# The residual stays on the chip and starts the sum of expert rows in PSUM

## The edit

`h` is written into the space of `QT` instead of `S` and stays there until the sum begins; the store to DRAM and the load back are gone. `add_rows` begins each tile's sum with two products of the identity and `h`, which set the whole of `pAcc`, and all rows are added to that. `finish` copies `pAcc` instead of adding. The next tile's `QT` is loaded in slot 52, behind these products, instead of slot 40.

```diff
-        QT = carve(KC * P).rearrange("p (k n) -> p k n", k=KC)
+        QT_flat = carve(KC * P)
+        QT = QT_flat.rearrange("p (k n) -> p k n", k=KC)
+        h = QT_flat
...
                 sp.wait_ge(s_ready.sem, s_ready.at(t - 1, MAPS))
+                sp.wait_ge(h_added.sem, h_added.at(t - 1, 1))
                 sp.dma_start(QT, q_dram[t]).then_inc(qt_loaded.sem, 16)
...
-                    if ty >= 0 and r == LAG // 2 - 2:
-                        sp.wait_ge(u_used.sem, u_used.at(ty, PICKS))
-                        sp.wait_ge(h_stored.sem, h_stored.at(ty, 1))
-                        sp.dma_start(hn[:, ty % 2, :], rows(h_dram, ty)).then_inc(h_back.sem, 16)
...
-                    if tf is not None and tf + 1 < TILES and s == 40:
+                    if tf is not None and tf + 1 < TILES and s == ROWS_AT + LAG // 2 + 2:
                         load_qt(tf + 1)
-                    if tf is not None and s == 25:
-                        sp.wait_ge(h_ready.sem, h_ready.at(tf, 1))
-                        sp.dma_start(rows(h_dram, tf), S[:, 0, :]).then_inc(h_stored.sem, 16)
...
-                for c in range(PAIR):
-                    pe.wait_ge(v_loaded[(g + c) % RV], 16 * ((g + c) // RV + 1))
-                pe.wait_ge(sel_ready.sem, g + PAIR)
                 if p == 0 and t:
                     pe.wait_ge(y_ready.sem, y_ready.at(t - 1, 1))
                 elif p == 0:
                     bank_free(0, 30, ("acc", 0), ("acc", 1))
+                if p == 0:
+                    pe.wait_ge(h_ready.sem, h_ready.at(t, 1))
+                    for n in range(2):
+                        last = nc.tensor.matmul(pAcc[:, n, :], ident[:, :], h[:, n * COLS:(n + 1) * COLS],
+                                                start=True, stop=False, skip_group_check=True)
+                    last.then_inc(h_added.sem, 1)
+                for c in range(PAIR):
+                    pe.wait_ge(v_loaded[(g + c) % RV], 16 * ((g + c) // RV + 1))
+                pe.wait_ge(sel_ready.sem, g + PAIR)
                 for n in range(2):
                     for c in range(PAIR):
                         last = nc.tensor.matmul(pAcc[half_rows(c), n, :], sel[:, (g + c) % RD, :],
                                                 v_ring[:, (g + c) % RV, n * COLS:(n + 1) * COLS],
-                                                start=(p == 0), stop=(p == PICKS - PAIR), skip_group_check=True)
+                                                start=False, stop=(p == PICKS - PAIR), skip_group_check=True)
...
-                v.tensor_tensor(S[:, 0, :], pS_row, hn[:, t % 2, :], ALU.add).then_inc(h_ready.sem, 1)
+                v.tensor_tensor(h, pS_row, hn[:, t % 2, :], ALU.add).then_inc(h_ready.sem, 1)
...
-                if c == 0 and h == 0:
-                    dve.wait_ge(h_stored.sem, h_stored.at(t, 1))
...
-                dve.wait_ge(h_back.sem, h_back.at(t, 1))
-                v.tensor_tensor(row_, pAcc.rearrange("p b n -> p (b n)"), row_, ALU.add).then_inc(y_ready.sem, 1)
+                v.tensor_copy(row_, pAcc.rearrange("p b n -> p (b n)")).then_inc(y_ready.sem, 1)
```

More of the change, by code:

```diff
@@ L209, in hybrid_layer @@
         q_dram = nc.dram_tensor("q_scratch", [TILES, P, KC * P], F32, kind="Internal").ap()
-        h_dram = nc.dram_tensor("h_scratch", [SEQ, D], F32, kind="Internal").ap()
         ident = sb("ident", [P, P])
@@ L330, in hybrid_layer @@
         x2_loaded = signal("x2_loaded", 1, 16)
-        h_stored = signal("h_stored", 1, 16)
-        h_back = signal("h_back", 1, 16)
+        h_added = signal("h_added", 1)
         y_stored = signal("y_stored", 1, 16)
@@ L998, in front_early @@
                     e.wait_ge(h_ready.sem, h_ready.at(t, 1))
-                    e.activation(S[:, 1, :], S[:, 0, :], ACT.Square, scale=1.0 / math.sqrt(D), accum_out=ssq_h)\
+                    e.activation(S[:, 1, :], h, ACT.Square, scale=1.0 / math.sqrt(D), accum_out=ssq_h)\
                      .then_inc(h_summed.sem, 1)
@@ L1181, in norm_h @@
                 dve.wait_ge(gain_spread.sem, gain_spread.at(t, 1))
-                v.scalar_tensor_tensor(hn[:, t % 2, :], S[:, 0, :], rms_h, pT.rearrange("p b n -> p (b n)"),
+                v.scalar_tensor_tensor(hn[:, t % 2, :], h, rms_h, pT.rearrange("p b n -> p (b n)"),
                                        ALU.mult, ALU.mult).then_inc(hn_ready.sem, 1)
```

## What the kernel has to compute

```
h = h + jnp.concatenate([oa, ob], axis=-1) @ w_out[l]
hn = rms_norm(h, ffn_norm_g[l])
h = h + peer_layer(hn, w_peer_q[l], peer_sub_keys[l], peer_u[l], peer_v[l])

# peer_layer, for each position, with idx the 8 x 16 experts picked and gates their softmax
act = gelu(einsum('cd,chkd->chk', xc, u_table[ic])) * gc
out = einsum('chk,chkd->cd', act, v_table[ic])
```

## The kernel as it stood

| | |
|---|---|
| time, median of 3 | 3361.47 us (3356.12 to 3365.7) |
| the profiled execution: its time, its span | 3360.25 us, 3357.7 us |
| TensorE (PE), weight loads (PEld) busy | 2460.0 us (73%), 1237.6 us (37%) |
| VectorE (DVE) busy | 2139.5 us (64%) |
| ScalarE (ACT) busy | 840.3 us (25%) |
| GpSimd (POOL) busy | 2236.9 us (67%) |
| DMA | 1228.18 MB, mean 366 GB/s |
| rows gathered by GpSimd (queue q0) | 1073.87 MB, 83.4% of the 16 DMA engines' span |
| h_scratch: 8 stores, 8 loads | 512 KB each, median 6.9 and 10.8 us to landing |
| granted TensorE clock, mean | 0.855 of full |

### Profiler output for the unedited kernel

The page is one execution under the profiler, slowest core; times in us unless marked ns, Lnnn a source line. Parts: engine busy times, 40 slices in busy tenths (PEclk is TensorE's granted clock), DMA queues, the critical chain, the costliest instruction groups (busy, mean ns, idle before and its releaser), DMA issues.

```text
span 3357.7 us, 32832 instructions
## 1 busy us (share of the span) xinstructions
PE 2460.0 (73%) x10272; PEld 1237.6 (37%) x10272; DVE 2139.5 (64%) x5638; ACT 840.3 (25%) x2613; POOL 2236.9 (67%) x2052
## 2 busy tenths in 40 slices
PE   7877788777988658766786669766886669775566
PEld 6565444543545423332333314332433324331111
DVE  2278454875547755578566866588576866587442
ACT  4222323322323223211321114211331124111111
POOL 0016775657666567777777777767777777777775
PEclk9788899988999878987988879887998879887767
DMA  8378999989999999999999999999999999999998
GB/s 259 112 258 314 369 367 366 401 331 357 371 374 387 335 342 357 388 405 402 383 368 403 405 387 373 373 406 402 385 379 406 406 399 338 394 405 369 408 409 339
DMA packets 390972, 1228.18 MB, mean 366 GB/s; under 512 B 44176, under 2 KB 85136, under 8 KB 390800
## 3 DMA queue, kind: packets, MB, share of 16 engines
q0 software_dynamic: 294912, 1073.87, 83.4%
q1 hardware_dynamic: 91472, 151.82, 12.6%
q10 hardware_dynamic: 4416, 0.40, 0.1%
HBM read 1213.88 MB, written 12.06 MB: 365 GB/s over the span
## 4 chain that ended last, share of the span: by engine, by line
PE 40%; POOL 18%; issue 16%; DMA 16%; DVE 8%; ACT 2%; SPq 0%; DVEq 0%; POOLq 0%
PE psum L822 19%; DMA big<-in_peer_v,big 11%; POOL big L598 9%; POOL big L609 9%; PE psum L664 7%; PE psum L706 3%; PE psum L793 3%; DVE big L1292 3%; PE psum L739 3%; PE psum L760 2%; DMA big<-in_w_in 2%; DMA big<-in_peer_u,big 2%; PE psum L723 1%; DMA big<-h_scratch 1%; ACT big L920 0%
## 5 line engine op out<-in xcount | busy, mean ns | idle before, releaser
L822 PE MATMUL psum<-big 128*64 128x512 f32 x4096 | 1273.6, 751 | 773.5 <-issue 701.2
L598 POOL DMA_INDIRECT big<-in_peer_u,big x1024 | 1116.9, 1091 | 721.5 <-issue 277.2
L1292 DVE CUSTOM_DVE_ANT_0 big<-big 128x1024 f32<-128x1024 f32 x1024 | 1240.5, 1223 | 557.7 <-DMA big<-in_peer_u,big 550.7
L609 POOL DMA_INDIRECT big<-in_peer_v,big x1024 | 1119.8, 1094 | 386.4 <-issue 277.0
L822 PEld LDWEIGHTS psum<-big 128*64 128x64 f32 x4096 | 324.3, 159 | 1438.3 <-issue 1426.8
L965 ACT ACTIVATE big<-big 128x64 f32<-128x64 f32 x1024 | 295.6, 338 | 929.4 <-PE psum L822 929.1
L793 PEld LDWEIGHTS psum<-big 128*128 128x128 f32 x2048 | 251.8, 200 | 89.6 <-issue 77.7
L793 PE MATMUL psum<-big 128*128 128x128 f32 x2048 | 270.1, 287 | 8.9 <-ACT big L1017 8.9
L1128 DVE CUSTOM_DVE_ANT_0 big<-psum,big 128x128 f32<-128x128 f32 (+7 forms) x128 | 96.9, 757 | 242.0 <-PE psum L706 240.1
L664 PE MATMUL psum<-big 128*128 128x256 f32 x960 | 236.3, 399 | 18.7 <-DMA big<-in_w_in 18.7
L664 PEld LDWEIGHTS psum<-big 128*128 128x128 f32 x960 | 183.2, 197 | 110.9 <-issue 64.1
(11 more groups left out here) (122 smaller groups left out, 1800.9 us busy)
## 6 DMA issues: line engine op xcount, KB each, us to landing
big<-in_w_peer_q SPq DMA_DIRECT2D x128, 512.0 KB, 8.5
big<-in_w_in SPq DMA_DIRECT2D x24, 1024.0 KB, 12.0
big<-in_peer_u,big POOLq DMA_INDIRECT x1024, 7.1
big<-in_peer_v,big POOLq DMA_INDIRECT x1024, 7.2
big<-in_w_out SPq DMA_DIRECT2D x24, 512.0 KB, 6.8
big<-in_w_in SPq DMA_DIRECT2D x48, 256.0 KB, 11.3
V<-in_x SPq DMA_DIRECT2D x8, 512.0 KB, 14.7
big<-in_x SPq DMA_DIRECT2D x8, 512.0 KB, 8.8
```

Of the source, the lines that this page charges most:

```text
L598: nc.gpsimd.indirect_dma_start(out=u_ring[:, g % RU, :], out_offset=None, in_=peer_u, in_offset=bass.IndirectOffsetOnAxis(ap=idx[:, t % 2, ...
L609: nc.gpsimd.indirect_dma_start(out=v_ring[:, g % RV, :], out_offset=None, in_=peer_v, in_offset=bass.IndirectOffsetOnAxis(ap=idx_v[:, t % ...
L822: last = nc.tensor.matmul(pAcc[half_rows(c), n, :], sel[:, (g + c) % RD, :], v_ring[:, (g + c) % RV, n * COLS:(n + 1) * COLS], start=(p == ...
L1292: v.tensor_tensor_reduce(out=row_, in0=row_, in1=hn[:, t % 2, :], scale=1.0, scalar=0.0, op0=ALU.mult, op1=ALU.add, accum_out=dot[:, t % 2 ...
```

## Measured

New time over old: 0.9952, so close to no change.

The changed kernel takes 3345.07 us (median of 22 runs, 3320.29 to 3352.48), the kernel before 3357.90 us (22 runs). The ratio is 0.9952, with a 95% interval of 0.9935 to 0.9969, so the kernel became faster by 16 us (10 to 22); the two medians lie 13 us apart, inside that interval. Single runs of one kernel scatter over 30 us, and the two profiled executions (spans of 3357.7 and 3349.5 us) are only one each.

What follows compares the result with a forecast made beforehand. The kernel was taken as bound by gathers of expert rows, issued by GpSimd, with DMA engines also full where weights stream. 3361 - 12 (traffic) - 3 (wait) + 4 (identity products) = 3350 us, range 3328 to 3369.

Steps and rivals of the forecast that it cites:

- The traffic, 12 us: Eight stores and eight loads of 512 KB removed, 8.4 MB: 21 to 23 us at full price, about half counted, 12 us.
- The reason given for the half: Loads back fall into stretches with full DMA engines, stores at their edge, so about half the price counts, 12 us.
- a stretch at 387 GB/s: Stretch without weight loads, 38 gathers in 50 us: GpSimd is the limit there and saved bytes bring nothing.
- The wait for the load of h, 3 us: Wait for the load back, 7.6 us in two tiles, goes; 3 us counted, as the rings of rows absorb part.
- The identity products, 2.5 us per tile and 4 us paid in all: Two products before each tile's first row: 17 us over seven boundaries; TensorE catches up, only about 4 us reach GpSimd.
- The strongest way to the other side: Boundary gap not absorbed, saved traffic hidden: all 17 us reach the gathers, 3378 us; chance of slower 0.15.
- The copy instead of the addition: The copy that replaces the addition in finish should take about the same 1.2 us.
- The later load of the queries: The load of the queries moves twelve slots later and still has most of a stage to land; no cost counted.

## Review

### Why the prediction was right, and where a step missed

**The main cause.** The kernel became faster by 16 us (ratio 0.9952, interval 0.9935 to 0.9969), from 3357.90 to 3345.07 us in the medians, because 8.4 MB no longer pass the DMA engines (`h` stored and loaded back, 512 KB each way in eight tiles). With the store and the load of `h` put back as dead traffic into the changed kernel, the time was that of the kernel before (3358.08 against 3357.44 us). With them taken out of the kernel before, and nothing else changed, it fell to 3348.92 us. The gathers of expert rows, 1074 of the changed kernel's 1220 MB, go through the same engines, and their median time to landing follows the round trip: 7.1 to 7.7 us in the traces with it, 6.6 to 6.7 us in those where nothing of it is left. In the stretches with weight loads from 1440 to 1500 us and from 1850 to 1900 us the DMA engines move 404 to 406 GB/s at a share of 1.03 in the trace of every run, with and without the round trip. That a byte saved beside such a stream lets the gathers land sooner is an argument from these rows, not a test.

**The forecast.** 3350 us with a range of 3328 to 3369 us, faster by 11 us; the time lies inside and the direction is right. The sum was 12 us for traffic, 3 us for a wait, and 4 us given back by the identity products. The runs resolve 6 to 12 us either way, so they bear out the sum and its largest term, and neither of the two small ones by its size.

**The traffic, 12 us.** The mechanism was right, one of its parts not. Full price is 2.8 us per MB, from the 151.82 MB and 12.6% of its queue, 23 us in all; about half of it was to count, the loads back in full, since they fall into stretches where the DMA engines are full, and the stores hardly, since they stand at the edge. Removing the traffic from the kernel before gave 13 us (5 to 22), putting it back into the changed kernel cost 15 us (6 to 24).

The reason given for the half is borne out only in part: 16.8 MB of stores added to the changed kernel cost 26 us where the store of `h` stood (slot 25, 1.5 us per MB) and 44 us inside the full stretch (slot 46, 2.6 us per MB). So a place inside is dearer, as forecast, but stores at the edge are not hidden, they cost about half. This was the step that missed: priced by these two runs, 4.2 MB inside and 4.2 MB at the edge make 17 us, an estimate, where the forecast had 12. The DMA share is above 1.0 at both places, so what makes the earlier one cheaper is open. The prediction also took a stretch at 387 GB/s, without weight loads, as one in which saved bytes bring nothing; the DMA share was already 1.00 there, and no run changed the traffic of such a stretch alone, so that stays untested.

The Trainium skill, "DMA: Bandwidth & Descriptors", section "Where 436 GB/s comes from", puts the ceiling of the path into SBUF at 435 GB/s and names about 358 GB/s as the limit of a core's share of HBM. This case's traces stay below the first, with at most 418 GB/s in any stretch shown here; with one core at work they exceed the second, at 406 GB/s over the 60 us from 1500 us on in the kernel before.

**The wait for the load of h, 3 us.** No run shows this gain. The sum in `finish` waited 7.6 us in two tiles of the trace before, and 3 of them were counted as gain. With the round trip back but its load six slots earlier, the trace showed no such wait, and the ratio to the kernel before was 0.9998, where the late load, with 11.0 us of wait in its trace, had 0.9996. The two ratios agree to within 12 us either way, which leaves room for 3 us as for none.

**The identity products, 2.5 us per tile and 4 us paid in all.** The size of the gap was wrong: 614 ns per record was read from products of which most ran at the full clock (their median is 592 ns). At the boundary TensorE has just waited for the finished sum, and the granted clock is at 0.5, that is 1.2 GHz, so the four records take 3.77 us, 26 us over seven boundaries, where 17 were forecast. That most of it is made up was right: with identities, copy and later query load in place and the traffic back, the kernel stood at -9 to +6 us from the kernel before, and the 4 us lie inside. On the way there more than 4 us reached GpSimd. Its waits for TensorE in the whole trace (us, times, longest) are, in the kernel before, the changed one and the one with four pairs of identity products per tile:

```profile
POOL big L609 <- PE psum L822: 109.4, 142, 4.3
POOL big L603 <- PE psum L822: 122.7, 146, 4.5
POOL big L603 <- PE psum L822: 134.7, 118, 9.3
```

With the round trip put back these waits were 117.6 and 115.6 us, and 99.4 us in the kernel before without it. So one pair of products per tile adds from 6 to 23 us of waiting, by single traces, while its cost in the time was not told from zero. Three things absorb the identities. One is the clock. At the boundary near 1550 us of the kernel before, the first rows of a tile ran at the low level, and the next pair of picks too:

```profile
1554.45 3.68 PE L822 MATMUL psum<-big 128*64 128x512 f32 x8 [3.13 <-DVE big L1312]
1560.31 3.35 PE L822 MATMUL psum<-big 128*64 128x512 f32 x8 [2.18 <-issue]
```

At the same boundary of the changed kernel the identities run at the low level and two pairs of picks behind them at the full one, so that the first pair is done about 5.6 us after the end of the copy instead of 3.8 us, and the second about 7.4 us after it instead of 9.4 us. The second thing stands in the same lines: the kernel before left TensorE idle for 2.18 us between the two pairs, and this idle time takes up a part of the identities as well. This boundary is the most favourable of the seven. Over all of them the second pair was done 6.4 to 10.6 us (mean 8.2) after the end of the addition before, and 7.4 to 12.2 us (mean 9.0) after the end of the copy in the changed kernel, so that of 3.8 us some 0.8 are left there on average. The stretches of the identities and of the rows behind them, granted clock 0.51 and then 1.00 (third column from the end):

```profile
1538.80:1542.60 3.80, 3.73 (x6) 1.20 (x6) 3.70 (x13) 0.00 (x0) 2.26 (x2) 0.51 1.03 411
1542.60:1546.20 3.60, 3.60 (x18) 1.07 (x17) 3.50 (x9) 0.59 (x2) 1.11 (x2) 1.00 1.02 418
```

The Trainium skill, "TensorE: Matmul & The Clock Gate", section "What's actually happening", gives 1.2 GHz to an idle array and 2.4 GHz to a busy one, and here the trace agrees with 0.51 and 1.00. The third is the backlog of the DMA engines: GpSimd waited 2.88 us for TensorE at this boundary, and their share stayed between 1.00 and 1.05. The backlog does not cover every boundary. At the first two, where other matmuls stand between the pairs, the share of the engines falls far below 1 for some microseconds with and without the identities. At the second (third number from the end the granted clock, then share and GB/s), in the kernel before and in the changed one:

```profile
1160.00:1165.00 5.00, 5.00 (x25) 1.84 (x23) 2.95 (x12) 3.25 (x18) 1.22 (x2) 1.00 0.11 44
```

```profile
1153.00:1158.00 5.00, 5.00 (x27) 3.24 (x26) 4.79 (x15) 1.51 (x7) 2.43 (x3) 1.00 0.43 124
```

The three were not told apart by a run.

**The strongest way to the other side.** A gap at the boundary that reaches the gathers in full, together with saved traffic that was hidden all along, was named, at 3378 us. Neither came: the traffic counted, and one pair of products stays within what is absorbed. The first half is real beyond that: with four pairs the identities took another 37 us over the seven boundaries, GpSimd waited 7.86 us instead of 2.88 at the boundary near 1550 us, the DMA share fell to 0.76 over 5 us, and the kernel took 3373.94 us, 32 us (22 to 42) above the changed kernel.

**The copy instead of the addition** took 1.2 us, as forecast. **The later load of the queries** was not measured by itself; no wait on it shows in the trace after, and its cost lies inside the -9 to +6 us above.

### What to carry to other kernels

Where one stream keeps the DMA engines full, price each saved byte at the rate of its queue (here 2.8 us per MB), and expect half to all of it, even where nobody waits for the transfer. A short extra piece of work in a gap costs nothing as long as the DMA engines still have a backlog; look at their share in windows of a few microseconds around each such gap, as it tells when the backlog ends; here it ended after the first two of seven gaps even without the extra work. A value that has to be added to a sum in PSUM can begin that sum through an identity product. The Trainium skill, "PSUM — Partial Sum Buffer", section "The four PSUM rules", recommends this for any start value but zero, or adding it afterwards, and the two kernels here are these two ways.

### What was not expected of the hardware

A piece of TensorE work right after a wait can pay for part of itself through the clock, at one boundary even for all of it: 3.77 us of identity products at the 1.2 GHz level were followed by 16 records of row products in 3.65 us, where before the change 8 records took 3.68 us. And a wait that the profile names as one engine's idle time, 7.6 to 11.0 us for a late load, showed no effect in the end-to-end time that the runs can resolve (to within 12 us), while 8.4 MB were worth 15 us (5 to 26) with the load so early that nothing waited for it.
